# A hybrid encoder step on eight cores: buffers, loads and engine order of the last stage redone

**Profiler page.** One profiled execution on the slowest core, in us unless ns is written; L12 is line 12 of the kernel. 1 busy time (PEld: TensorE's weight loads), 2 busy tenths in 40 slices (PEclk: granted clock), 3 DMA queues, 4 the chain that ended last, 5 costly groups with the idle time before them and its releaser, 6 DMA issues.

```text
span 1398.8 us, 21478 instructions; the slowest of 8 cores (1378.2 to 1398.8 us)
## 1 busy us (share of the span) xinstructions
PE 1206.2 (86%) x6786; PEld 559.1 (40%) x6786; DVE 995.5 (71%) x1459; ACT 736.8 (53%) x1261; POOL 765.5 (55%) x565
## 2 busy tenths in 40 slices
PE   2488976999999988999999989999999899997631
PEld 0133323354545443444444444444444435454310
DVE  1554536697979679878787887878788779776624
ACT  3035435456565645474747365656564655654521
POOL 0126403375757475757575756666676756555623
PEclk9587777899999999999999999999999999999766
DMA  9785474645434563344426652435256453231362
GB/s 290 233 279 153 144 233 139 178 135 122 136 91 143 127 221 90 107 117 140 122 90 146 212 155 68 158 98 157 71 168 173 151 135 136 65 121 31 119 170 82
DMA packets 157730, 199.64 MB, mean 143 GB/s; under 512 B 107306, under 2 KB 111402, under 8 KB 156596
## 3 DMA queue, kind: packets, MB, share of 16 engines
q1 hardware_dynamic: 157308, 197.16, 47.5%
q10 hardware_dynamic: 312, 1.10, 0.3%
HBM read 137.35 MB, written 35.45 MB: 124 GB/s over the span
## 4 chain that ended last, share of the span: by engine, by line
PE 37%; issue 20%; DVE 16%; POOL 13%; DMA 9%; ACT 3%; SPq 1%; DVEq 0%; POOLq 0%; ACTq 0%
PE bank L271 37%; POOL QD L1375 5%; POOL KI L1373 3%; DMA WOG<-w_ada 2%; DVE MIXB L1106 2%; DVE ST L1062 2%; DVE KT L1105 2%; DMA X<-w_adaf 2%; DMA E<-modscr 2%; DVE XU L976 2%; DVE E L1096 1%; DVE XU L968 1%; DVE WOG L1010 1%; POOL MIXA L1362 1%; DVE KI L1082 1%
## 5 line engine op out<-in xcount | busy, mean ns | idle before, releaser
L271 PE MATMUL bank<-HT,Win 128*128 128x512 bf16 (+1 forms) x2720 | 615.8, 380 | 38.3 <-ACT VH L669 15.1
L271 PEld LDWEIGHTS bank<-HT,Win 128*128 128x128 bf16 x2720 | 253.2, 101 | 333.5 <-issue 93.9
L271 PE MATMUL bank<-Win,HT 128*128 128x512 bf16 (+1 forms) x1040 | 244.6, 390 | 19.4 <-DMA HT<-XU 17.6
L1341 POOL TENSOR_TENSOR SBF<-ST,DEC 128x512 bf16<-128x512 f32 x124 | 198.6, 1605 | 73.4 <-DVE ST L1062 58.8
L1322 POOL TENSOR_TENSOR X<-X,SHF 128x1024 f32<-128x1024 f32 x64 | 172.3, 2706 | 7.8 <-DVE X L1020 7.8
L1062 DVE SCALAR_TENSOR_TENSOR ST<-ST,DEC,bank 128x128 f32<-128x128 f32 x496 | 138.4, 338 | 39.9 <-PE bank L271 30.8
L1362 POOL TENSOR_TENSOR MIXA<-SG,KI 128x512 bf16<-128x512 f32 (+1 forms) x68 | 98.8, 1455 | 120.2 <-DVE KI L1082 120.2
L271 PE MATMUL bank<-WOG,MIXA 128*128 128x512 bf16 x512 | 133.9, 401 | 29.2 <-DVE WOG L1010 12.9
L271 PEld LDWEIGHTS bank<-Win,HT 128*128 128x128 bf16 (+1 forms) x1040 | 102.2, 100 | 139.5 <-issue 40.1
L1373 POOL TENSOR_TENSOR KI<-TH,EI 128x512 bf16<-128x512 f32 (+1 forms) x68 | 94.1, 1384 | 110.3 <-ACT EI L708 106.9
L271 PE MATMUL bank<-WOG,MIXB 128*128 128x512 bf16 x512 | 127.9, 389 | 0.0
(11 more groups left out here) (142 smaller groups left out, 1509.8 us busy)
## 6 DMA issues: line engine op xcount, KB each, us to landing
X<-xp SPq DMA_DIRECT2D x64, 512.0 KB, 6.1
yp<-X SPq DMA_DIRECT2D x64, 512.0 KB, 3.8
XU<-xp SPq DMA_DIRECT2D x63, 512.0 KB, 5.1
XU<-w_out SPq DMA_DIRECT2D x24, 512.0 KB, 4.5
X<-w_ada SPq DMA_DIRECT2D x8, 1024.0 KB, 8.9
X<-w_adaf SPq DMA_DIRECT2D x8, 1024.0 KB, 7.4
X<-w_in SPq DMA_DIRECT2D x6, 1024.0 KB, 15.0
WOG<-w_in SPq DMA_DIRECT2D x5, 1024.0 KB, 14.5
```

The source lines that it names most:

```text
L271: return nc.tensor.matmul(out, lhsT, rhs, start=start, stop=True, skip_group_check=True)
L1341: nc.gpsimd.tensor_tensor(SBF[:, n, :, :], S[:], dec.unsqueeze(2).broadcast_to([128, 4, 128]), ALU.mult).then_inc(s_sbf.sem, 1)
```

**Starting point.**

| | before |
|---|---|
| median of 3 runs | 1399.34 us |
| the profiled execution, its time | 1400.38 us |
| its span on the slowest core (core 6) | 1398.8 us |
| spans of the eight cores | 1378.2 to 1398.8 us |
| PE busy over the span | 86% |
| DVE busy | 71% |
| POOL busy | 55% |
| ACT busy | 53% |
| DMA reads and writes of HBM, mean | 124 GB/s |
| POOL addition of the shift to a 128x1024 tile, mean of 64 | 2.71 us |

**Computes.**

```python
h = rmsnorm(x, norm_g) * (1.0 + scale[:, None]) + shift[:, None]
z = h @ w_in                       # 1024 -> 3584: u, v, ga | q, f, i, gb, 512 columns each
v = layernorm(v, ln_v_g, ln_v_b)   # returned for the sample
sp = jnp.einsum('gij,bnjgc->bnigc', Wm, vr) + ...
a_out = u * sp * jax.nn.silu(ga)
# HGRN2, 4 heads of 128, blocks of 32 (prompt) or 16 (sample) positions
b = jnp.cumsum(log_f, axis=2)
q_dec, k_inv = q * jnp.exp(b), k * jnp.exp(-b)
att = jnp.where(causal, jnp.einsum('bnthd,bnshd->bnhts', q_dec, k_inv), 0.0)
o = att @ v + q_dec @ S_start      # S: carried state, returned
b_out = rmsnorm(o, gnorm_g) * jax.nn.silu(gb)
out = jnp.concatenate([a_out, b_out], axis=-1) @ w_out
x = x + gate[:, None] * out
y = rmsnorm(x, g_final) * (1.0 + scale_f[:, None]) + shift_f[:, None]
```

**Change tried.** The steady iterations keep their calls. For the tail the sample's intermediate results get other places: views into `HT`, `EI`, `E`, `XU` and `Win` instead of the buffers of the prompt groups. The x tiles of the last prompt group are loaded into the columns of `Win` of i and gb, once the sample's projection has read them, and not into `X` after the stores of group NP - 2. `w_out` goes by way of `TH`, `Q`, `SG` and `SHB` into the columns of v and f of `Win`; its first four loads are listed right behind the transposes of group NP - 1. The order of the calls in each engine's tail is new. The last tile's addition of the shift is done by VectorE. The diff, cut to its core:

```diff
 
     WinF = flat(Win[:]).bitcast(F32)
-    WOSF = [WinF[:, k * 1024:(k + 1) * 1024] for k in range(6)]
-    WOS = flat(Win[:])[:, 16384:24576].rearrange("p (k d) -> p k d", k=8)
-    GATES = WinF[0:64, 12288:13312]
-    SSM = [WinF[:, 13312 + i * 512:13824 + i * 512].rearrange("p (h v) -> p h v", h=4) for i in range(2)]
-    XS, GFS, SHFS = flat(XU[0:64, 2:4, :]), WinF[0:64, 6144:7168], WinF[0:64, 7168:8192]
+    WinR = WinF.rearrange("p (k c) -> p k c", k=8)
+    GATES, GFS, SHFS = (WinR[0:64, 2 * i:2 * i + 2, 512:1024] for i in range(3))
+    XL = [WinR[:, 2 * t:2 * t + 2, 1280:1792] for t in range(4)]
+    SSM = [XU[:, i, :].rearrange("p (h v) -> p h v", h=4) for i in range(2)]
+    XS = flat(XU[0:64, 2:4, :])
+    KIS, QDS, KTS, ATTS, MIXBS = HT[:, 4:8, 64:192], HT[:, 0:4, 64:128], HT[:, 4:8, 192:320], HT[:, 0:4, 128:192], HT[:, 0:4, 448:512]
+    IBS, SBFS, RSS = HT[:, 0:4, 192:320], HT[:, :, 320:448], EI[:, :, 128:192]
     VHF, XG, LGROW, LBROW = XU[0:64, 4, :], XU[0:64, 5, :], GB[0:64, 0:512], GB[0:64, 512:1024]
 
...
 
-        return XS if GR[p].smp else X[:, t, :]
+        return two(XS) if GR[p].smp else XL[t] if p == NP - 1 else two(X[:, t, :])
...
+    s_yd = sig("s_yd")
     s_xz, s_vf = sig("s_xz"), sig("s_vf")
 
     def live(g):
@@ -223,10 +255,12 @@
 
     def wout_slot(sq, k):
 
-        return X[:, k % 4, :] if sq == 0 else flat(XU[:, 2 * (k % 3):2 * (k % 3) + 2, :]) if sq < NSEQ else WOSF[k % 6]
+        if sq == NSEQ:
+            return [TH[:, :, 64:320], Q[:, :, 64:320], SG[:, :, 64:320], SHB[:].rearrange("p (a c) -> p a c", a=4)][k % 4]
+        return X[:, k % 4, :] if sq == 0 else flat(XU[:, 2 * (k % 3):2 * (k % 3) + 2, :])
...
         pe_v(pe, g, 0)
         for h in range(4):
             pe_att(pe, p, h)
+        pe_ds(pe, p, 0)
         for h in range(4):
             pe_fm(pe, g, "f", h, OF, s_f, (s_th, s_th.at(g, h)))
-        pe_ds(pe, p, 0)
+        pe_ds(pe, p, 2)
         for h in range(4):
             pe_fm(pe, g, "q", h, OQ, s_q, (s_qs, s_qs.at(g, h)))
-            if h == 1:
-                pe_ds(pe, p, 2)
+        pe_ds(pe, p, 4)
         for h in range(4):
             pe_fm(pe, g, "gb", h, OGB, s_gb, (s_sgb, s_sgb.at(g, h)))
-            if h == 1:
-                pe_ds(pe, p, 4)
+        pe_ds(pe, p, 6)
+        pe_tm(pe, g, "i", 0, OI, s_i, (s_ib, s_ib.at(g, 0)))
         for h in range(4):
             pe_fm(pe, g, "ga", h, OGA, s_ga, (s_sg, s_sg.at(g, h)))
-            if h == 1:
-                pe_ds(pe, p, 6)
-        pe_tm(pe, g, "i", 0, OI, s_i, (s_ib, s_ib.at(g, 0)), keep=True)
         for cg in range(4):
             pe_fm(pe, g, "u", cg, OU, s_u, (s_ug, s_ug.at(g, cg)))
-        for cg in range(4):
             pe_sp(pe, g, cg)
-        for h in (0, 2):
-            pe_o(pe, p, h)
-            pe_o(pe, p, h + 1)
-            pe_ms(pe, p, h)
-            pe_ms(pe, p, h + 1)
-            pe_o_done(p, h)
-        let_go(("i", g, 0))
-        for i in range(4):
-            pe_out(pe, p, i, "a")
+        pe_o(pe, p, 0)
+        pe_o(pe, p, 1)
+        pe_out(pe, p, 0, "a")
+        pe_out(pe, p, 1, "a")
+        pe_ms(pe, p, 0)
+        pe_ms(pe, p, 1)
+        pe_o_done(p, 0)
+        pe_o(pe, p, 2)
+        pe_o(pe, p, 3)
+        pe_out(pe, p, 2, "a")
+        pe_ms(pe, p, 2)
+        pe_ms(pe, p, 3)
+        pe_o_done(p, 2)
+        pe_out(pe, p, 3, "a")
         for h in range(4):
             pe_att(pe, g, h)
         for i in range(4):
             pe_out(pe, p, i, "b")
         pe_out_done(p)
-        pe_ds(pe, g, 0)
-        pe_out(pe, p, 4, "ab")
-        pe_out(pe, p, 5, "ab")
         pe_o(pe, g, 0)
         pe_o(pe, g, 1)
-        pe_out(pe, p, 6, "ab")
+        pe_out(pe, p, 4, "ab")
         pe_ms(pe, g, 0)
         pe_ms(pe, g, 1)
         pe_o_done(g, 0)
-        pe_out(pe, p, 7, "ab")
+        pe_out(pe, p, 5, "ab")
         pe_o(pe, g, 2)
         pe_o(pe, g, 3)
+        pe_out(pe, p, 6, "ab")
         pe_ms(pe, g, 2)
         pe_ms(pe, g, 3)
         pe_o_done(g, 2)
+        pe_out(pe, p, 7, "ab")
+        pe_ds(pe, g, 0)
         pe_out(pe, g, 0, "ab")
         pe_out(pe, g, 1, "ab")
...
     def act_wos(act, k):
 
         j = wout_order[8 * NSEQ + k]
-        nc.scalar.activation(WOS[:, k, :], wout_slot(NSEQ, k), AF.Copy)._wait_ge(d_wo[j].sem, wout_in(NSEQ, k)).then_inc(s_wos.sem, 1)
+        if k == 0:
+            act.wait_ge(s_v.sem, s_v.done(NP))
+            act.wait_ge(s_f.sem, s_f.done(NP))
+        nc.scalar.activation(Win[:, k, 512:3584].rearrange("p (j c) -> p j c", j=2)[:, :, 0:512].rearrange("p j (a c) -> p j a c", a=2),
+                             wout_slot(NSEQ, k).rearrange("p (j a) c -> p j a c", j=2), AF.Copy)._wait_ge(
+            d_wo[j].sem, wout_in(NSEQ, k)).then_inc(s_wos.sem, 1)
 
     def act_tail(act):
         g, p, q = NP, NP - 1, NP - 2
-        act_f(act, g, 0)
-        act_f(act, g, 1)
+        act_sq2(act, q, 0)
         act_vh(act, g)
-        act_f(act, g, 2)
-        act_f(act, g, 3)
-        for h in (0, 1):
+        for h in range(4):
+            act_f(act, g, h)
+        for h in range(4):
             act_q(act, g, h)
-        for h in (2, 3):
-            act_q(act, g, h)
-        act_gb(act, g, 0)
-        act_gb(act, g, 1)
-        act_sq2(act, q, 0)
-        act_gb(act, g, 2)
-        act_gb(act, g, 3)
         act_sq2(act, q, 1)
-        act_ga(act, g, 0)
-        act_ga(act, g, 1)
+        for h in range(4):
+            act_gb(act, g, h)
+        act_ib(act, g, 0)
+        act_wos(act, 0)
         act_sq2(act, q, 2)
-        act_ga(act, g, 2)
-        act_ga(act, g, 3)
+        for h in range(4):
+            act_ga(act, g, h)
         act_sq2(act, q, 3)
-        act_ln(act, g, 0)
-        act_ln(act, g, 1)
-        act_kk(act, g, 0)
-        act_kk(act, g, 1)
-        for h in (0, 2):
-            act_osq(act, p, h)
-            act_osq(act, p, h + 1)
-            act_rl(act, p, h)
-            act_rl(act, p, h + 1)
-            act_re(act, p, h)
-            act_re(act, p, h + 1)
-            act_e(act, g, h // 2)
-        act_ib(act, g, 0)
-        act_ln(act, g, 2)
-        act_ln(act, g, 3)
-        act_kk(act, g, 2)
-        act_kk(act, g, 3)
+        act_wos(act, 1)
+        for h in range(4):
+            act_ln(act, g, h)
+        act_osq(act, p, 0)
+        act_osq(act, p, 1)
+        for h in range(4):
+            act_kk(act, g, h)
+        act_rl(act, p, 0)
+        act_rl(act, p, 1)
+        act_re(act, p, 0)
+        act_re(act, p, 1)
+        act_osq(act, p, 2)
+        act_osq(act, p, 3)
+        act_e(act, g, 0)
+        act_e(act, g, 1)
+        act_rl(act, p, 2)
+        act_rl(act, p, 3)
+        act_re(act, p, 2)
+        act_re(act, p, 3)
         act_e(act, g, 2)
         act_e(act, g, 3)
+        for k in range(2, 5):
+            act_wos(act, k)
         act_sq2(act, p, 0)
-        for k in range(4):
-            act_wos(act, k)
         act_sq2(act, p, 1)
         for h in (0, 2):
             act_osq(act, g, h)
@@ -864,9 +907,11 @@
             act_rl(act, g, h + 1)
             act_re(act, g, h)
             act_re(act, g, h + 1)
+            if h == 0:
+                act_wos(act, 5)
+        act_wos(act, 6)
+        act_wos(act, 7)
         act_sq2(act, p, 2)
-        for k in range(4, 8):
-            act_wos(act, k)
         act_sq2(act, p, 3)
         act_sq2(act, g, 0)
...
-            dve.wait_ge(d_smp.sem, 64)
-            dve.wait_ge(d_spo.sem, 16 * NSEQ)
-            dve.wait_ge(s_so.sem, NSEQ)
-            nc.vector.tensor_tensor(ST[n][:], b, SSM[n], ALU.add)._wait_ge(s_ds.sem, s_ds.at(p, n)).then_inc(s_st8.sem, 1)
+            dve.wait_ge(d_smp.sem, 32)
+            dve.wait_ge(s_sbf.sem, s_sbf.at(p, n))
+            nc.vector.tensor_tensor(SSM[n], b, SSM[n], ALU.add)._wait_ge(s_ds.sem, s_ds.at(p, n)).then_inc(s_st8.sem, 1)
...
+    def dve_yl(dve):
+
+        q, t = NP - 1, 3
+        nc.vector.tensor_tensor(xr(q, t), xr(q, t), two(SHF[:]), ALU.add)._wait_ge(s_fin.sem, s_fin.at(q, t)).then_inc(s_yd.sem, 1)
+
     def dve_tail(dve):
         g, p, q = NP, NP - 1, NP - 2
-        for h in range(4):
-            dve_att(dve, p, h)
         dve_bn(dve, g, 0)
+        dve_att(dve, p, 0)
+        dve_att(dve, p, 1)
         dve_nb(dve, g)
+        dve_att(dve, p, 2)
+        dve_att(dve, p, 3)
         for n in range(8):
             dve_st(dve, p, n)
-        for h in (0, 1):
+        dve_u(dve, g, 0)
+        dve_sp(dve, g, 0)
+        dve_u(dve, g, 1)
+        dve_sp(dve, g, 1)
+        dve_fin(dve, q, 0)
+        dve_u(dve, g, 2)
+        dve_sp(dve, g, 2)
+        dve_u(dve, g, 3)
+        dve_sp(dve, g, 3)
+        for h in range(4):
             dve_scan(dve, g, h)
-        dve_fin(dve, q, 0)
         dve_fin(dve, q, 1)
-        for cg in range(4):
-            dve_u(dve, g, cg)
-        for cg in range(4):
-            dve_sp(dve, g, cg)
         dve_rn(dve, p, 0)
         dve_rn(dve, p, 1)
         dve_fin(dve, q, 2)
         dve_fin(dve, q, 3)
```

(169 more changed lines are left out.)

63 lines of the change are left out of this document (32 added, 31 removed).

**Predicted.** The prediction took the tail, some 123 us with no engine near full, to be bound by order and transfers. Its terms 21 + 5 + 8 + 5 = 39 us gave 1399.3 - 39 = 1360 us, range 1347 to 1377 us.

**After the run.** The kernel now needs 3.2% less time.

The kernel after takes 1354.78 us as the median of 4 runs, beside 1399.17 us for the kernel before (4 runs). The ratio is 0.9682, with a 95% interval of 0.9648 to 0.9717: some 44 us, or 3.2%, faster.

A forecast was written before the change was run, and what follows sets the result against it.

The forecast's parts named there:

- The wait in the middle, 21 us for the residual additions and 5 us for the casts of w_out: Last prompt group's output projection: additions resume at about 1329 instead of 1350.5, 21 us; earlier casts of w_out, 5 us.
- The 5 us for the casts of w_out: Sample's output projection: its 5.7 us wait for the casts of w_out goes as they come earlier, 5 us.
- The first stretch, 5 us for two shift additions of GpSimd: Ahead of 1323 us: sample's gating and products no longer stand behind two shift additions of 2.71 us each, 5 us.
- The end, 8 us: End of the tail: three prompt stores sent earlier and the v output computed before take off 8 us.
- The risk, that the early loads hold back the prompt group's transposes: Tail: early loads on all cores delay transposes and x tiles, stalling engines by more than 21 us; slower, chance 0.03.
- The 1408 us named for this case: Whole kernel: the time at about which it would end if early loads stalled the engines beyond the old 21 us wait.

**Why the prediction was right, and which of its steps were not.**

The forecast was 1360 us, 39 us less; the kernel took 1354.8 us, 44.4 less. The tail, from the sample's input projection to the end, is 43.5 us shorter as a mean of the cores. It is read in three stretches: the first up to the second half (with MIXB) of the output projection of the last prompt group's first two tiles, the middle from there to the sample's output projection, the end from there on. They lost 7.9, 26.7 and 9.0 us.

The largest single cause of the outcome is that the last prompt group's x tiles, the carried state and w_out are loaded while the engines still work, so that the sample's transposes no longer queue behind them. When all these transfers were put back late in the kernel after, and with them the sample's state product in its old place ahead of the other tiles' output projection, the middle stretch went from 17.8 to 43.2 us, against 44.5 before the change, and the kernel took 1371.9 us beside 1398.8 us for the kernel before (ratio 0.982, against 0.968 for the whole change). That is 19 us of time, under half of the gain. The rest is in the first stretch and the end, which in that kernel were still 9.5 and 12.8 us shorter than before the change: the order of the engines and of the stores. Of this part only the place of the shift additions, about 6 us, was tested by a run. The parts do not simply add up, since engines that wait in one stretch do work there that another stretch is then spared.

- *The wait in the middle, 21 us for the residual additions and 5 us for the casts of w_out.* Right in size: this stretch lost 26.7 us. The prediction took VectorE to be held by the transposes alone; its state sum waited 1.9 us longer, for the store of the last prompt state. The prediction gave two reasons for the 21 us, early loads and a state product moved behind the output projection. The first is shown. The second failed as a reason for this kernel: with the state product alone put back early, the kernel took 0.968 of the time of before, just as after the change, since the transposes land in 2.3 us instead of 12.1, are issued 0.1 us after their operands instead of 10.2, and the product no longer waits for them. It counts only with the burst in place: in the kernel before it alone brought 12.6 us (0.991).
- *The 5 us for the casts of w_out.* The wait itself was there (5.71 us before, 1.94 us after), but it was not worth 5 us by itself: with w_out loaded and cast late again the wait was 3.84 us and the whole tail only 0.6 us longer, because the first stretch was 1.3 us shorter and the end 2.5, where VectorE and GpSimd had finished prompt tiles in the wait. So w_out counts as a part of the burst, and not as a term beside it. The x tiles do count by themselves: loaded late they alone cost 8.0 us in the middle and 9.8 us of the time.
- *The first stretch, 5 us for two shift additions of GpSimd.* The mechanism was right, its size too small: the stretch lost 7.9 us, and putting the shift additions back in front cost about 6 us of that stretch and 5.9 us of time. They hold up the sample's gating products (MIXA) and, once more, its products for the attention (KI and QD). The remaining 2 us or so were not isolated.
- *The end, 8 us.* The stretch lost 9.0 us. That is read from the two traces and was not tested by a run: the sample's scaling on VectorE takes 1.27 us instead of 5.65, 4.4 us less, and from the end of GpSimd's last addition to the end of the span it is 3.4 us instead of 11.7, since the store of the sample is issued at once and not 6.4 us later behind the v, state and prompt stores; some 4 us went the other way, as the last state sums and a prompt tile now stand ahead of the sample's square sum and power.
- *The risk, that the early loads hold back the prompt group's transposes.* It did not come: these landed 4.3 us after their issue, and 4.5 us before the change. They are ahead of w_out in the queue's order, and the first state product of that group starts 2.9 us after the sample's first matmul, where it was 9.6. The 1408 us named for this case follow from no sum: without the 21 us, the forecast would have been 1381 us.

So the sum was 39 for 43.5 us of tail; the terms were too small by 3 us in the first stretch, by 1 in the end and by 0.7 in the middle.

**What to carry to other kernels.**

In a tail, the last stage in which a pipeline runs dry, look first at what the queue is asked to move while all engines are idle, and ask which of it could have been asked for earlier if it had somewhere to go; here the way to get there was to find buffers whose last reader comes early, not faster transfers. Parts of one burst can't be priced one by one: undoing x, w_out and the place of one product singly gave 11.8 us of middle stretch, undoing them together with the load and cast of the carried state 25.4 us. And moving the consumer out of the way helps only until the next consumer in an engine's fixed order meets the same burst, as the kernel before did, where 12.7 us of the middle stretch came back, of some 27.

**What the runs showed of the hardware.**

VectorE instructions with two SBUF tensor inputs took 2.5 to 4.4 times as long beside GpSimd's shift additions in these rows. In the kernel after, two of the prompt's MIXB products, the same 128x512 instruction, stand on both sides of one of GpSimd's 128x1024 additions (timeline: start us, us):

```profile
1301.44 2.34 POOL L1381 TENSOR_TENSOR X<-X,SHF 128x1024 f32<-128x1024 f32 x1 [1.16 <-DVE X L1065]
...
1302.00 2.34 DVE L1153 SCALAR_TENSOR_TENSOR MIXB<-KT,PAR,SGB 128x512 bf16<-128x512 f32 x1
...
1304.97 0.92 DVE L1153 SCALAR_TENSOR_TENSOR MIXB<-KT,PAR,SGB 128x512 bf16<-128x512 f32 x1
```

2.34 us beside the addition and 0.92 us after it; the sample's scaling likewise went from 5.65 us beside 4.63 us of shift additions to 1.27 us alone. By the Trainium skill, "Advanced Engine Details and Errata", section "GPSIMD Details", the Pool engine (GpSimd) shares a read and a write interface with VectorE and conflicts with VectorE's instructions that have two SBUF inputs; these rows agree.

The DMA engines moved no less beside working engines. Over ten microseconds at a DMA share of about 1.0 the core moved 259 and 306 GB/s with the engines nearly idle (before, from 1330 and from 1340 us), and 321 GB/s with VectorE, ScalarE and GpSimd at about 90% (after, 1294 to 1304 us). The transfers in these stretches are not the same ones, so this is no price, but nothing in it shows a slower transfer beside working engines.
